# Front and merged stage joined without a barrier, bias table moved beside block 0, and weight casts moved into the attention

## The diff under test

There are four parts.

- The bias table leaves the constants part. Its matmuls run behind the four first transposes, its exponential in block 1, and its store and loads on SyncE behind the stores of block 0. The first x tiles are loaded in the constants part, and of w_in only X and G are; K, Q and V are issued after the barrier.
- The barrier between the front and the merged stage is gone. The tiles are laid out so that those of the attention lie over tiles that are free early (w_in, nT, xt, nb). PE waits for the last evictions and gate tanhs, ACT and DVE for the last projection, and SyncE issues the first q, k, v and strip loads (`sp_main_first`) inside the front, once all of k, q and v is stored.
- Pieces 16 to 31 of the casts (w_up, and a part of w_down) leave the front. The 30 pieces from 16 on are issued two at a time, every 12 steps from step 0 to step 168.
- The load of all of w_down into SBUF goes from step 124 to step 192.

```diff
 def pool_consts(k, pool):
-    pool.dma_start(out=k.wbd[:], in_=k.wbd_d).then_inc(k.d_wbd, 16)
-    for kind in KIND:
+    load_w_in(k, pool, ("X", "G"))
+    pool.dma_start(out=k.wbd[:], in_=k.wbd_d).then_inc(k.d_wbd, 16)
 def sp_consts(k, sp):
...
-    sp.dma_start(out=k.relb[:], in_=k.relb_d).then_inc(k.d_rel, 16)
-    sp.dma_start(out=k.oh[:], in_=k.oh_d).then_inc(k.d_rel, 16)
+    for m in range(4):
+        load_x_first(k, sp, m)
+    sp.wait_ge(k.d_prm, 48)
+def sp_bias(k, sp):
     sp.wait_ge(k.s_gv, 3)
     sp.dma_start(out=k.gv_t.ap(), in_=k.gv_sb[:]).then_inc(k.d_gv, 16)
     sp.wait_ge(k.s_gvx, 1)
-    sp.dma_start(out=k.gvx_t.ap(), in_=k.gvx_sb[:]).then_inc(k.d_gv, 16)
+    sp.dma_start(out=k.gvx_t.ap(), in_=k.gv_sb[:]).then_inc(k.d_gv, 16)
     sp.wait_ge(k.d_gv, 32)
     for h in range(NH):
         for i, cc in enumerate((0, GV_LEN - 1)):
             src = bass.AP(tensor=k.gv_t, offset=h * GV_LEN + cc, ap=[[0, P], [1, 1]])
             sp.dma_start(out=k.farb[:, h, i:i + 1], in_=src).then_inc(k.d_farb, 16)
     sp.wait_ge(k.d_farb, 16 * 2 * NH)
+def pe_bias(k, pe):
     pe.wait_ge(k.d_rel, 32)
     for n in range(3):
+        if n == 2:
+            pe.wait_ge(k.s_gv, 1)
+        pe.matmul(k.pg[n % 2][0:NH, 0:gv_cols(n)], lhsT=k.relb[:], rhs=k.oh[:, n * 512:n * 512 + gv_cols(n)], start=True,
+                  stop=True).then_inc(k.s_gvm, 1)
+def dve_bias(k, dve):
+    for n in range(3):
+        dve.wait_ge(k.s_gvm, n + 1)
+        dve.tensor_copy(out=k.gv_sb[:, n * 512:n * 512 + gv_cols(n)], in_=k.pg[n % 2][0:NH, 0:gv_cols(n)]).then_inc(k.s_gv, 1)
+def act_bias(k, act):
+    act.wait_ge(k.d_gv, 16)
+    act.activation(out=k.gv_sb[:], in_=k.gv_sb[:], func=AF.Exp).then_inc(k.s_gvx, 1)
 def sp_front(k, sp):
...
+            if b == NB:
+                for sem in (k.d_kst, k.d_qst, k.d_vst):
+                    sp.wait_ge(sem, 16 * NB)
+                sp_main_first(k, sp)
             sp.wait_ge(k.s_u, b - 1)
...
+            if b == 0:
+                sp_bias(k, sp)
 def pe_front(k, pe):
     for m in range(4):
         turn(m)
+    pe_bias(k, pe)
     pe.wait_ge(k.d_wbd, 16)
+    pe.wait_ge(k.s_gv, 3)
 def act_front(k, act):
...
+        if b == 1:
+            act_bias(k, act)
 def dve_front(k, dve):
     take_turned(3)
+    dve_bias(k, dve)
     scale_weights("X")
 def cast_pieces(k, pool, first, last):
...
-        elif n < 24:
-            src, dst, sem, r = ((k.w_gate_d, k.w_gate_b, k.d_cast_gate, (n - 8) // 2) if n % 2 == 0 else
-                                (k.w_up_d, k.w_up_b, k.d_cast_up, (n - 8) // 2))
+        elif n < 16:
+            src, dst, sem, r = k.w_gate_d, k.w_gate_b, k.d_cast_gate, n - 8
+        elif n < 24:
+            src, dst, sem, r = k.w_up_d, k.w_up_b, k.d_cast_up, n - 16
 def pool_front(k, pool):
+    load_w_in(k, pool, ("K", "Q", "V"))
...
-            cast_pieces(k, pool, 4 * (b - 1), 4 * (b - 1) + 2)
+            cast_pieces(k, pool, 2 * b - 2, 2 * b - 1)
...
-            cast_pieces(k, pool, 4 * (b - 1) + 2, 4 * b)
+            cast_pieces(k, pool, 2 * b - 1, 2 * b)
+def sp_main_first(k, sp):
+    sp.wait_ge(k.s_fil, GROUPS * NB)
+    sp.wait_ge(k.s_nT, NT)
     load_unit(k, sp, 0)
     load_kv(k, sp, 0)
     load_strip(k, sp, 0)
     for c in range(1, KVR):
         load_kv(k, sp, c)
     load_unit(k, sp, 1)
     load_strip(k, sp, 1)
+def sp_main(k, sp):
     sp.dma_start(out=k.gfin[:], in_=k.gfin_d).then_inc(k.d_gfin, 16)
...
-        if step == 124:
+        if step == 192:
             sp.wait_ge(k.d_cast_down, 16 * FC)
             sp.dma_start(out=k.wd[:], in_=k.w_down_b.rearrange("(f p) n -> p f n", p=P)).then_inc(k.d_wd, 16)
 def pe_main(k, pe):
+    pe.wait_ge(k.s_eva, evictions(GROUPS * NB - 1, ACT_KINDS))
+    pe.wait_ge(k.s_evd, evictions(GROUPS * NB - 1, DVE_KINDS))
+    pe.wait_ge(k.s_nT, NT)
+    pe.wait_ge(k.s_tr_g, 16 * NB)
 def act_main(k, act):
+    act.wait_ge(k.s_fil, GROUPS * NB)
+    act.wait_ge(k.s_nT, NT)
 def dve_main(k, dve):
-    dve.wait_ge(k.d_gfin, 16)
+    dve.wait_ge(k.s_fil, GROUPS * NB)
 def pool_main(k, pool):
...
-        if step % 32 == 0 and step < BSTEP:
+        if step % 12 == 0 and step < 12 * 15:
             pool.wait_ge(k.s_p, step + 1)
-            cast_pieces(k, pool, 32 + 4 * (step // 32), 36 + 4 * (step // 32) if step < 96 else 24 + FC)
+            cast_pieces(k, pool, 16 + 2 * (step // 12), 18 + 2 * (step // 12))
 def build_nc():
...
+                k.relb = right(st, "relb", [32, 4])
+                k.oh = right(st, "oh", [32, GV_LEN])
+                k.gv_sb = right(st, "gv_sb", [NH, GV_LEN])
+                k.ptr = [psum(st, "ptr%d" % i, [P, DC, P], BF16) for i in range(2)]
                 k.pj = [psum(st, "pj%d" % i, [P, TB]) for i in range(4)]
                 k.pg = [psum(st, "pg%d" % i, [P, TB]) for i in range(2)]
-                k.ptr = [psum(st, "ptr%d" % i, [P, DC, P], BF16) for i in range(2)]
-                nc.all_engine_barrier()
```

More of the change, by code:

```diff
@@ L232, with load_w_in @@
 XR = 4
-def pool_consts(k, pool):
-    pool.dma_start(out=k.wbd[:], in_=k.wbd_d).then_inc(k.d_wbd, 16)
-    for kind in KIND:
+def load_w_in(k, pool, kinds):
+    for kind in kinds:
         c0 = COL0[kind]
@@ L241, in pool_consts @@
                            in_=k.w_in_d.rearrange("(j p) n -> p j n", p=P)[:, j:j + 4, c0:c0 + 512]).then_inc(k.d_win[kind], 16)
+def pool_consts(k, pool):
+    load_w_in(k, pool, ("X", "G"))
+    pool.dma_start(out=k.wbd[:], in_=k.wbd_d).then_inc(k.d_wbd, 16)
 def sp_consts(k, sp):
@@ L247, in sp_consts, with load_x_first @@
     sp.dma_start(out=k.ident[:], in_=k.ident_d).then_inc(k.d_prm, 16)
-    sp.dma_start(out=k.relb[:], in_=k.relb_d).then_inc(k.d_rel, 16)
-    sp.dma_start(out=k.oh[:], in_=k.oh_d).then_inc(k.d_rel, 16)
+    for m in range(4):
+        load_x_first(k, sp, m)
+    sp.wait_ge(k.d_prm, 48)
+def load_x_first(k, sp, m):
+    if m >= XR:
+        sp.wait_ge(k.s_nb, m - XR + 1)
+        sp.wait_ge(k.s_sq, m - XR + 1)
+    sp.dma_start(out=k.xt[m % XR][:], in_=k.x_d[m * P:(m + 1) * P, :]).then_inc(k.d_xt[m % XR], 16)
+def sp_bias(k, sp):
     sp.wait_ge(k.s_gv, 3)
@@ L259, in sp_consts @@
     sp.wait_ge(k.d_farb, 16 * 2 * NH)
-    sp.wait_ge(k.d_prm, 48)
-def pe_consts(k, pe):
+def pe_bias(k, pe):
     pe.wait_ge(k.d_rel, 32)
     for n in range(3):
-        m = pe.matmul(k.ps_gv[:, n, 0:gv_cols(n)], lhsT=k.relb[:], rhs=k.oh[:, n * 512:n * 512 + gv_cols(n)], start=True, stop=True)
-    m.then_inc(k.s_gvm, 1)
+        if n == 2:
[9 more added lines that the diff above has]
+    act.activation(out=k.gv_sb[:], in_=k.gv_sb[:], func=AF.Exp).then_inc(k.s_gvx, 1)
 def dve_consts(k, dve):
@@ L289, in dve_consts @@
                                scalar2=None, op0=ALU.mult))
-    dve.wait_ge(k.s_gvm, 1)
-    for n in range(3):
-        dve.tensor_copy(out=k.gv_sb[:, n * 512:n * 512 + gv_cols(n)], in_=k.ps_gv[:, n, 0:gv_cols(n)]).then_inc(k.s_gv, 1)
 def act_consts(k, act):
@@ L301, in act_consts @@
     act.activation(out=k.tmpc[:, 4:12], in_=k.tmpc[:, 4:12], func=AF.Ln, bias=1.0).then_inc(k.s_act0, 1)
-    act.wait_ge(k.s_gv, 3)
-    act.activation(out=k.gvx_sb[:], in_=k.gv_sb[:], func=AF.Exp).then_inc(k.s_gvx, 1)
 def gv_cols(n):
@@ L324, in load_x @@
     def load_x(m):
[L325 to L329, removed]
+        load_x_first(k, sp, m)
+    sp.dma_start(out=k.relb[:], in_=k.relb_d).then_inc(k.d_rel, 16)
+    sp.dma_start(out=k.oh[:], in_=k.oh_d).then_inc(k.d_rel, 16)
+    for m in range(4, 8):
         load_x(m)
@@ L710, in main_tiles @@
     k.gfin = left(st, "gfin", [P, D])
-    k.junk = left(st, "junkm", [P, D], BF16)
+    k.junk2 = left(st, "junkm", [P, D], BF16)
     k.ss = left(st, "ss", [P, 8])
     k.rr = left(st, "rr", [P, 8])
+    k.yb = left(st, "yb", [P, 4, TB], BF16)
+    k.la = [left(st, "la%d" % i, [P, TB]) for i in range(2)]
+    k.lu = [left(st, "lu%d" % i, [P, TB]) for i in range(2)]
+    k.lh = [left(st, "lh%d" % i, [P, TB]) for i in range(2)]
+    k.lg = [left(st, "lg%d" % i, [P, TB], BF16) for i in range(2)]
+    k.hcar = left(st, "hcar", [P, 4])
     k.qb = [left(st, "qb%d" % i, [P, TB], BF16) for i in range(2)]
@@ L727, in main_tiles @@
     k.mixA = left(st, "mixA", [P, NH, TB], BF16)
[L728 to L733, removed]
     k.ps_s = psum(st, "s", [P, 2, TB])
@@ L831, in load_x @@
     sp.dma_start(out=k.hblk[:, s, :], in_=k.x_d[r0:r0 + P, :]).then_inc(k.d_x[s], 16)
-def sp_main(k, sp):
+def sp_main_first(k, sp):
+    sp.wait_ge(k.s_fil, GROUPS * NB)
+    sp.wait_ge(k.s_nT, NT)
     load_unit(k, sp, 0)
@@ L1062, in sum_squares @@
         dve.wait_ge(k.s_free, group_at("D" if ph else "O", i, s, 1).n + 1)
-        dve.scalar_tensor_tensor(out=k.junk[:], in0=k.hblk[:, s, :], scalar=1.0, in1=k.hblk[:, s, :], op0=ALU.mult, op1=ALU.mult,
+        dve.scalar_tensor_tensor(out=k.junk2[:], in0=k.hblk[:, s, :], scalar=1.0, in1=k.hblk[:, s, :], op0=ALU.mult, op1=ALU.mult,
                                  accum_out=k.ss[:, j % 8:j % 8 + 1]).then_inc(k.s_ss, 1)
```

(22 more changed lines are left out.)

## The computation

```python
n = rms_norm(x, attn_norm_g)
q, k, v, xr, gr = split(n @ w_in)                    # 512 columns each
# attention, per head h, with d = 64 and v of 128 columns
bias = rel_bias[t5_bucket(key_pos - q_pos)]          # constant beyond |128|
a1, a2 = softmax(q1 @ k1.T / 8 + bias), softmax(q2 @ k2.T / 8 + bias)
y_attn = rms_norm((a1 - lam * a2) @ v, subln_g) * (1 - lambda_init)
# recurrence, forward and backward over the 4096 positions
xc = conv4(xr); r = sigmoid(xc @ w_rg + b_rg); i = sigmoid(xc @ w_ig + b_ig)
a = exp(-8 * r * softplus(-lru_lambda)); u = sqrt(1 - a**2) * (i * xc)
y_lru = gelu(gr) * (scan_fwd(a, u) + scan_bwd(a, u))
h = x + concat(y_attn, y_lru) @ w_out
n2 = rms_norm(h, ffn_norm_g)
h = h + (silu(n2 @ w_gate) * (n2 @ w_up)) @ w_down
out = rms_norm(h, final_norm_g)
```

## Baseline

| what | us |
|---|---|
| time, median of 3 runs (lowest to highest) | 2671.04 (2670.18 to 2678.2) |
| the profiled execution's own time | 2671.53 |
| its span on the slowest core (cores 2658.7 to 2670.5) | 2670.5 |
| PE busy | 2355.1 (88%) |
| ACT busy | 1475.3 (55%) |
| DVE busy | 1307.1 (49%) |
| POOL busy | 278.6 (10%) |

### Its profile

One profiled execution on the slowest core, in us unless ns is written; L12 is line 12 of the kernel. 1 busy time (PEld: TensorE's weight loads), 2 busy tenths in 40 slices (PEclk: granted clock), 3 DMA queues, 4 the chain that ended last, 5 costly groups with the idle time before them and its releaser, 6 DMA issues.

```text
span 2670.5 us, 48908 instructions; the slowest of 8 cores (2658.7 to 2670.5 us)
## 1 busy us (share of the span) xinstructions
PE 2355.1 (88%) x17030; PEld 1225.6 (46%) x17030; DVE 1307.1 (49%) x1803; ACT 1475.3 (55%) x1597; POOL 278.6 (10%) x416
## 2 busy tenths in 40 slices
PE   1988878168899999999999999999998999999898
PEld 0433333035445555555555455555554555455443
DVE  1476776513354455445443544454545443544443
ACT  1366656468756655655665566555655665566210
POOL 1143343200000010001000100010000000000100
PEclk9999989579899999999999999999999999999999
DMA  8267985475544434533553445335433552443251
GB/s 155 72 164 174 194 181 149 128 201 143 176 120 136 136 113 136 150 105 123 144 150 102 131 141 156 107 122 149 144 106 87 162 157 91 120 136 111 65 141 63
DMA packets 319900, 356.53 MB, mean 134 GB/s; under 512 B 15400, under 2 KB 241832, under 8 KB 318672
## 3 DMA queue, kind: packets, MB, share of 16 engines
q1 hardware_dynamic: 312512, 328.22, 41.8%
q0 software_dynamic: 7152, 25.17, 6.6%
HBM read 319.67 MB, written 78.23 MB: 149 GB/s over the span
## 4 chain that ended last, share of the span: by engine, by line
PE 68%; DVE 3%; ACT 3%; issue 3%; SPq 2%; DMA 1%; POOL 0%; DVEq 0%; ACTq 0%; POOLq 0%
PE ps_x L974 24%; PE ps_o L926 15%; PE ps_x L980 12%; PE ps_s L913 11%; PE ps_x L965 4%; ACT sb_PT L1009 2%; DVE sb_PT L1089 1%; SPq L820 1%; ACT sb_P L1004 1%; PE ps_x L913 1%; PE ps_x L969 0%; SPq L807 0%; DVE sb_n2T L1044 0%; DVE sb_ga L1052 0%; DVE sb_oo L1099 0%
## 5 line engine op out<-in xcount | busy, mean ns | idle before, releaser
L1009 ACT ACTIVATE sb_PT<-ps_s,sb_farb 128x1024 bf16<-128x1024 f32 x788 | 879.1, 1116 | 597.7 <-PE ps_s L913 597.2
L974 PE MATMUL ps_x<-sb_n2T,sb_wr 128*128 128x512 bf16 x2816 | 704.4, 384 | 18.7 <-DVE sb_ga L1052 11.9
L926 PEld LDWEIGHTS ps_o<-sb_vr,sb_PT 128*128 128x128 bf16 x8192 | 544.3, 99 | 256.8 <-issue 64.0
L926 PE MATMUL ps_o<-sb_vr,sb_PT 128*128 128x129 bf16 x8192 | 648.1, 223 | 14.7 <-DVE sb_PT L1089 10.9
L913 PE MATMUL ps_s<-sb_qb,sb_kr 64*128 64x512 bf16 x1920 | 379.9, 391 | 96.3 <-DMA sb_vr<-v_s 46.9
L974 PEld LDWEIGHTS ps_x<-sb_n2T,sb_wr 128*128 128x128 bf16 x2816 | 235.9, 98 | 351.8 <-issue 143.3
L980 PE MATMUL ps_x<-sb_wd,sb_actT 128*128 128x512 bf16 x1408 | 348.0, 381 | 0.0
L1052 DVE SCALAR_TENSOR_TENSOR sb_ga<-sb_tg,ps_x 128x512 f32<-128x512 f32 x176 | 120.6, 685 | 463.4 <-ACT sb_tg L1017 463.3
L1089 DVE TENSOR_TENSOR sb_PT<-sb_P,sb_strip 128x1024 bf16<-128x1024 f32 x184 | 224.1, 1224 | 227.9 <-ACT sb_P L1004 169.1
L391 PE MATMUL ps_pj<-sb_nT,sb_win 128*128 128x512 bf16 x1024 | 246.2, 399 | 20.7 <-DVE sb_win L568 8.9
L1004 ACT ACTIVATE sb_P<-ps_s 128x1024 f32<-128x1024 f32 x172 | 176.4, 1025 | 158.3 <-PE ps_s L913 149.2
(11 more groups left out here) (99 smaller groups left out, 1824.9 us busy)
## 6 DMA issues: line engine op xcount, KB each, us to landing
sb_wr<-w_gate_b SPq DMA_DIRECT2D x88, 512.0 KB, 4.7
sb_wr<-w_up_b SPq DMA_DIRECT2D x88, 512.0 KB, 6.1
sb_vr<-v_s SPq DMA_DIRECT2D x128, 260.0 KB, 3.7
sb_kr<-k_s SPq DMA_DIRECT2D x128, 256.0 KB, 3.1
sb_strip<-gvx_scr SPq DMA_DIRECT2D x32, 576.5 KB, 6.2
sb_xt<-x SPq DMA_DIRECT2D x32, 512.0 KB, 7.3
sb_hblk<-x SPq DMA_DIRECT2D x32, 512.0 KB, 5.0
sb_wr<-w_out_b SPq DMA_DIRECT2D x32, 512.0 KB, 4.7
```

Source lines behind the costliest of these rows:

```text
L926: m = pe.matmul(out_region(k, r), lhsT=k.PT[g % NPT][:, w, s * P:(s + 1) * P], rhs=vc[:, kt % KT_CHUNK, 0:129], start=(kt == 0 and r % 3 = ...
L974: m = pe.matmul(bank(k, g), lhsT=slot[:].rearrange("p (j n) -> p j n", j=DC)[:, j, cols], rhs=k.n2T[:, j, :], start=(j == 0), stop=(j == D ...
L1009: act.activation(out=k.PT[g % NPT][:], in_=src, func=AF.Exp, bias=k.farb[:, h, side:side + 1]).then_inc(k.s_p, 1)
```

## Measured

The kernel needs nearly the same time, 0.5% more.

Before the change the kernel takes 2677.3 us, with it 2688.07 us (medians of 20 runs each). The ratio is 1.005, with a 95% interval of 1.0032 to 1.0067: slower by 0.5%, where a gain of 39 us was forecast.

A forecast was written before the change was run, and what follows sets the result against it. TensorE was taken to bound most of the span, with ScalarE pacing the first query block. From 2671 us, 26 at the start and 13 between front and merged stage were subtracted, giving 2632 us, range 2614 to 2650.

The forecast's parts named there:

- the moved casts fit: First attention block: 7.9 MB of added casts fit, at a DMA share of 0.52 and 139 GB/s before.
- w_down at step 192 comes well before its use: Merged stage: the w_down load, issued at step 192, comes well before its use; no cost was put on it.
- The seam term: Between front and merged stage: exponentials begin at once without the barrier; of 25 us about 13 remain, the rest awaits chunk 3.
- The start term: Kernel start: x, X and G weights load from about 2 us; first projection near 37 instead of 63.39, gain 26 us.
- The bias table: Kernel start: its matmuls (4.42 us) and their copies now stand between transposes and projection.
- the sum: Whole kernel: 2671 - 26 (start) - 13 (between front and merged stage) = 2632 us.
- The front gained nothing from fewer casts: Front: it waits for its engines, so it gains little from the absence of the moved casts.
- The way to slower that the prediction named: Casts starve the keys (37 us) and bias loads hold up SyncE and x (21 us): 2690 us; slower given 0.04.
- Its first half: Merged stage: casts starve the ring of keys for all of their 7.9 MB at 211 GB/s, 37 us.
- the second: Start: bias loads behind block 0 hold up SyncE, and with it x, for the 21 us they took before.

## Looking back

### Why the prediction was wrong

The change made the kernel 0.5% slower (ratio 1.005, interval 1.0032 to 1.0067), where 2632 us was forecast. The cause is that it moved weight traffic to places where other transfers were waited for. With the casts and the load of w_down put back and all the rest of the change kept, the kernel took 0.9876 of the time before (0.9842 to 0.9911), or 2644.79 us; that is inside the range of the forecast, with a gain of 29 us in the profiled executions instead of 39. The span of the changed kernel is 37.8 us longer than that of this one (2679.5 against 2641.7 us): 21.1 us lie ahead of step 127, the end of the first attention block (696.22 against 675.15 us), and 16.5 us between it and the last scores (1807.5 against 1791.0 us).

**The step that failed: "the moved casts fit".** The prediction let 7.9 MB of casts fit into the first 128 attention steps because the DMA engines were busy for 52% there, and moved 139 GB/s against 211 in a fuller stretch. The bytes were even too many: 7.9 MB is what the whole merged stage gained, and its first 128 steps gained 5.8 (9.4 MB of casts against 3.7). Two things were wrong with the step.

- The price of a cast was taken from its output bytes at 211 GB/s. In the run with four pairs of w_up casts close together, Pool's queue, which carries the casts, moved 5.29 MB from 540 to 600 us in 73.7% of the DMA engines' time, which is 120 GB/s; loads alone had moved 359 GB/s shortly before. In the changed kernel, from 500 to 620 us, it moved 7.26 MB in 38.1% of their time, 159 GB/s. A pair of w_up (1.44 MB of output) is then worth 9 to 12 us of all DMA engines, as an estimate from these two rates, where 211 GB/s had made 7 us of it.
- A mean share says nothing on the moment. The pairs issued at 506.93 and 520.29 us met the last store of the front: it took 26.63 us instead of 5.0. The first three chunks of keys (24 steps) were loaded by then, but SyncE issued none of the further loads of the merged stage until the store had landed at 540. The pairs at 570.38 and 588.63 us lie ahead of a load of values that took 19.19 us. With the first pair at step 26 but the next ones only 6 steps apart, the store was quick (6.05 us) and PE waited 36.9 us for values a little later; step 127 came at 703.01 us and the kernel took 1.0092 of the time before. With the same four pairs of w_up 20 steps apart, step 127 came at 675.94 us, PE waited 26.6 us for values ahead of it instead of 44.4, and the kernel took 0.996 (0.9938 to 0.9982).

The Trainium skill, page "DMA: Bandwidth & Descriptors", section "Queues, rings and completion order", says that each DMA engine goes round between the queues that have work for it, one packet at a time. The trace agrees: the casts are in Pool's queue and the last store of the front in that of SyncE, and the store took five times as long.

**The step "w_down at step 192 comes well before its use" looked at the wrong transfer.** The load did come in time for w_down. But it is 5.8 MB in one transfer, and SyncE's queue carries the FFN weights behind it. At step 124, where the load was before the change (697.03 us), the next FFN weights were issued 53 us later. At step 192 one pair of them is issued every 10 to 13 us; PE waited 15.07 us for it. The kernel before with only this step changed took 1.0073 of its time (1.004 to 1.0107) with a wait of 15.6 us for the same weights; the changed kernel with the load in 11 pieces of 0.5 MB, spread over 30 steps, had no such wait (a single run, 2665.93 us). The Trainium skill, page "DMA: Bandwidth & Descriptors", section "Queues, rings and completion order", says that on each DMA engine the descriptors of a ring are consumed in order, though a later one may finish its write first. The trace agrees: the load of keys issued right behind w_down needed 24.8 us to landing, where such a load has a median of 3.1, and landed 3.7 us ahead of w_down. Its issue alone took 19.20 us, where most such issues take 0.3 to 0.4 us.

**The seam term (13 us) was right in its mechanism.** The forecast was that ScalarE, without the barrier, begins its exponentials right behind the square roots that end its work in the front, and then runs out of keys after 24 steps. It began at 505.3 us, right behind the roots, and did run out. In the changed kernel the term is about 1 us, since the casts ate it: 12 us ahead at the roots, 13 at the resumption and 7 at step 127. With casts and load put back, step 127 comes 27.8 us earlier than before (675.15 against 702.98); 12.8 of these the kernel was ahead at the roots already (499.35 against 512.19), and 15 come from the seam. One figure in the term was off: the loads issued ahead are 3.0 MB by their sizes and not 3.5.

**The start term was too large.** 26 us were forecast and 14.8 measured (48.64 against 63.39 us). Four of the missing 11 us lie at the first barrier: x and the X and G weights were to be there near 25 us, and the barrier opened at 29.3 us, when the last transfer that Pool had issued ahead of it had landed (the gate weights `wbd`, issued at 4.74 and landed 24.1 us later). Before the change it opened at 45.35 us, behind the last of w_in (issued at 8.9 and landed 35.7 us later), and not behind the bias values, which had landed by 40.2 us. With the G weights and `wbd` issued behind the barrier it opened at 20.3 us. The other 7 us lie between barrier and projection: 12 us were forecast for norm, transposes, scaling and bias table, and 19.3 measured. Some 4 of them are the issue of the K, Q and V weights, with which Pool was busy until 34.2 us while the norm statistics waited for it. The bias table was about as forecast: 7.1 us lie between transposes and projection, with 3.0 before the change. So even the kernel with casts and load put back, whose time lies in the forecast range, did not follow the sum: the start and the front gave 12.8 us instead of 26, and the seam 15 instead of 13.

**What held.** The front gained nothing from fewer casts: from 130 to 400 us the DMA share fell from 0.81 to 0.57, and PE did as much (219.55 and 218.37 us busy). The bias loads behind block 0 held SyncE from 99.39 to 128.28 us and the x loads behind them still went out earlier than before (129.63 against 138.67 us). The way to slower that the prediction named, keys starved for the worth of all casts (37 us) and SyncE held up by the bias loads (21 us), was given 4%. Its first half is what happened, with 21 us; the second did not, as the kernel was still 12 of its 14.8 us ahead at the roots. It did not name the w_down load.

### What to carry to other kernels

Traffic that is in nobody's way in one stage can't be moved by its bytes and by the mean DMA share of the new stage: look for the store or load there that an engine or queue waits for, and at how long such a transfer takes with the moved ones beside it. Space background transfers so that each one has passed before the next, and cut a long transfer into pieces issued some steps apart if a queue that feeds the engines carries it. When a barrier goes, ask what the next wait in order is: here the exponentials started 36 us earlier and the first block ended 28 us earlier at best, since the loads behind the last store set the pace.

### What the runs showed of the hardware

- Casts from f32 to bf16 between DRAM buffers fill the DMA engines at a lower rate than plain transfers, counted in output bytes. With four pairs close together the engines moved 112 to 124 GB/s at a share of 0.97 to 1.07, against 359 GB/s at 1.07 with loads alone. Over the whole span of the kernel before, Pool's queue (the casts and the loads of w_in) moved 25.17 MB in 6.6% of the engines' time, which is 143 GB/s, and SyncE's queue 328.22 MB in 41.8%, 294 GB/s. So an output byte of a cast takes two to three times the time of a plain one. The f32 source is twice the output, which may be a part of it; this was not taken apart.
- The barrier over all engines opened, three times over, within about 1 us of the landing of the last transfer that Pool had issued ahead of it: at 29.3, 45.35 and 20.3 us, for transfers that were issued last near 4.7, 9 and 2.5 us and whose longest landing times were 24.1, 35.7 and 17.4 us. No instruction of the kernel waits for these transfers there. The x loads are not what held it: in the changed kernel they had landed by 18 us, eleven before it opened.
